# One group's weight sums moved ahead of the feed-forward steps, and ScalarE's high parts one place later

**Profiler page.** One profiled execution on the slowest core, in us unless ns is written; L12 is line 12 of the kernel. 1 busy time (PEld: TensorE's weight loads), 2 busy tenths in 40 slices (PEclk: granted clock), 3 DMA queues, 4 the chain that ended last, 5 costly groups with the idle time before them and its releaser, 6 DMA issues.

```text
span 1408.8 us, 25852 instructions
## 1 busy us (share of the span) xinstructions
PE 1369.1 (97%) x10477; PEld 1332.5 (95%) x10477; DVE 1032.7 (73%) x1407; ACT 744.1 (53%) x1063; POOL 315.4 (22%) x264
## 2 busy tenths in 40 slices
PE   7999999999999999999999999999999999999997
PEld 7899999998899899979989999999999999999996
DVE  5729999886533555632798688888988888798884
ACT  7562254439532433422557465563857657584763
POOL 6746494215523212104510111010000000000000
PEclk9999999999999999999999999999999999999997
DMA  9948595544776643496558898889695555556642
GB/s 346 281 155 193 151 173 165 112 150 106 211 233 160 229 123 70 122 368 204 159 195 267 230 243 235 274 230 295 212 327 186 183 180 180 185 189 213 197 152 61
DMA packets 142613, 279.87 MB, mean 199 GB/s; under 512 B 17240, under 2 KB 33944, under 8 KB 140832
## 3 DMA queue, kind: packets, MB, share of 16 engines
q1 hardware_dynamic: 122400, 240.97, 52.0%
q0 software_dynamic: 17280, 33.56, 14.7%
q10 hardware_dynamic: 2816, 3.70, 0.8%
HBM read 260.07 MB, written 85.22 MB: 245 GB/s over the span
## 4 chain that ended last, share of the span: by engine, by line
PE 70%; DVE 12%; ACT 6%; DMA 4%; issue 3%; POOL 3%; SPq 1%; DVEq 0%; ACTq 0%; POOLq 0%
PE ps L2302 32%; PE ps L1731 6%; PE ps L1844 6%; DVE ps L2515 6%; PE ps L2138 6%; PE m L2302 6%; PE ps L2243 3%; PE m L1812 2%; PE ps L2172 1%; PE ps L2091 1%; PE m L2051 1%; DMA raw_a<-in_wt 1%; POOL w_split L928 1%; DMA raw_a<-sums 1%; PE ps L2359 1%
## 5 line engine op out<-in xcount | busy, mean ns | idle before, releaser
L928 POOL TENSOR_TENSOR w_split<-w_raw,w_split 128x512 fp32r<-128x512 f32 x114 | 160.7, 1452 | 388.8 <-ACT w_split L1048 388.8
L1844 PE MATMUL ps<-a_op,w_split 128*128 128x344 f32 x1440 | 233.0, 321 | 0.3 <-DVE a_op L2414 0.3
L1844 PEld LDWEIGHTS ps<-a_op,w_split 128*128 128x128 f32 x1440 | 226.6, 188 | 1.0 <-DVE a_op L2414 0.6
L1556 ACT ACTIVATE comb_a<-raw_a 128x1024 fp32r<-128x1024 f32 x148 | 154.1, 1054 | 121.3 <-DMA raw_a<-in_wt 74.3
L2302 PE MATMUL ps<-d_op,comb_a 128*128 128x258 f32 x1512 | 193.6, 285 | 3.1 <-ACT p L1571 2.8
L2302 PE MATMUL ps<-u_op,comb_a 128*128 128x258 f32 x1512 | 190.0, 283 | 5.9 <-DVE d_f L2954 2.4
L2302 PEld LDWEIGHTS ps<-u_op,comb_a 128*128 128x128 f32 x1512 | 184.6, 189 | 8.1 <-issue 3.9
L2302 PEld LDWEIGHTS ps<-d_op,comb_a 128*128 128x128 f32 x1512 | 187.3, 190 | 5.1 <-issue 4.5
L2933 DVE TENSOR_TENSOR comb_a<-raw_a,comb_a 128x1024 fp32r<-128x1024 f32 x148 | 179.6, 1218 | 0.0
L2515 DVE SCALAR_TENSOR_TENSOR ps<-conv_in,par,ps 128x1024 f32<-128x1024 f32 x103 | 133.0, 1291 | 3.3
L1731 PE MATMUL ps<-a_op,w_split 128*128 128x344 f32 x576 | 91.6, 320 | 0.0
(11 more groups left out here) (372 smaller groups left out, 2354.3 us busy)
## 6 DMA issues: line engine op xcount, KB each, us to landing
raw_a<-sums SPq DMA_DIRECT2D x167, 256.0 KB, 3.2
raw_a<-in_wt SPq DMA_DIRECT2D x129, 256.0 KB, 3.1
w_raw<-in_wt SPq DMA_DIRECT2D x59, 512.0 KB, 3.9
sums<-in_wt POOLq DMA_DIRECT2D x24, 1024.0 KB, 11.8
sums<-in_wt SPq DMA_DIRECT2D x12, 1024.0 KB, 9.1
sums<-sums SPq DMA_DIRECT2D x12, 1024.0 KB, 6.6
raw_c<-sums SPq DMA_DIRECT2D x43, 256.0 KB, 3.9
raw_b<-sums SPq DMA_DIRECT2D x42, 256.0 KB, 3.0
```

Of the source, the lines that this page charges most:

```text
L928: gp.tensor_tensor(split(t, slot)[:, 1, part, :], src, split(t, slot)[:, 0, part, :].bitcast(F32), ALU.subtract).then_inc(w_low_done, 1)
L1556: act.activation(pair_of(j)[0][:, 0:n_, 0], pair_of(j)[1][:, 0:n_, 1], ACT.Copy).then_inc(comb_high, 1)
L1844: last = pe.matmul(PS[0][:, b, 0:CB], w_split[:, p % 2, wp, k, :], a_op[:, k, xp, b * CB:(b + 1) * CB], start=(k == 0 and j == 0), stop=(k ...
```

**Old kernel.**

- median of three runs: 1413.93 us (1413.62 to 1416.25)
- profiled execution: its time, its span: 1410.5 us, 1408.8 us
- busy PE, DVE, ACT, POOL: 1369.1 (97%), 1032.7 (73%), 744.1 (53%), 315.4 us (22%)
- mean granted TensorE clock: 0.992
- mean DMA rate: 199 GB/s

**Computes.**

```python
  x = x + W_out [ ConformerConvGroup(h) ; GLAGroup(h) ],  h = RMSNorm(x)
  x = x + CrossAttn(RMSNorm(x), memory K/V)   (4 heads, 256 memory tokens)
  x = x + W_down relu(W_up RMSNorm(x))^2
final RMSNorm.
```

**Modification.** Four edits. (1) `SUM_TIMES` gets six groups that start five tiles apart where five started six apart, so that the seventh group takes the place of the sixth during the attention tiles, and only the eighth is left in `LATE_SUMS`. (2) TensorE's `half_sums` of the second half leave step 0 (between (0,4) and (0,5)) for step 1 (behind (1,1)), into other PSUM banks; `keep_sums` goes from step 0 to step 1, and the wait for it from step 1 to step 2. (3) `square_half(11)` goes from ahead of the steps to behind `add_second(0)`. (4) ScalarE takes its pairs from a new list, `HIGH_PAIRS`, one place later, and makes the first of them ahead of `hidden_top`.

```diff
+HIGH_PAIRS = [(PAIRS[s - 1][-1:] if s else []) + PAIRS[s][:-1] for s in range(LAST_STEP)]
+HIGH_PAIRS[-1] = HIGH_PAIRS[-1] + PAIRS[LAST_STEP - 1][-1:]
...
-SUM_TIMES = [[T_IN - 3 + 6 * g + d for d in (0, 1, 2, 3, 7, 8, 12, 13)] for g in range(5)]
+SUM_TIMES = [[T_IN - 3 + 5 * g + d for d in (0, 1, 2, 3, 7, 8, 12, 13)] for g in range(6)]
...
-LATE_SUMS = {6: ((1, 2, 3, 4), (5, 6, 7, 8), (10, 10, 11, 12), (13, 13, 14, 14), (16, 17, 17, 17), (19, 19, 20, 20)),
+LATE_SUMS = {7: ((1, 2, 3, 4), (5, 6, 7, 8), (10, 11, 12, 13), (14, 15, 17, 18), (20, 20, 21, 21), (22, 23, 24, 25))}
...
-                act.activation(halves2(rstd[:, half_cols(1)]), two_banks(1), ACT.Copy).then_inc(sums_read, 2)
+                act.activation(halves2(rstd[:, half_cols(1)]), two_banks(0), ACT.Copy).then_inc(sums_read, 2)
...
-                pairs = iter(PAIRS[s])
+                pairs = iter(HIGH_PAIRS[s])
...
+                comb_top(next(pairs, N_PAIR))
                 if after_up and p:
                     hidden_top(s - 1, "all")
-                comb_top(next(pairs, N_PAIR))
...
                 comb_top(next(pairs, N_PAIR))
                 if kind == "up":
                     relu_first(s)
-                    if s == 0:
+                    if s == 1:
                         keep_sums()
                     relu_pair(s)
                 for j in pairs:
...
-                if s == 1 and i in (0, 2):
+                if s == 2 and i in (0, 2):
                     pe.wait_ge(sums_read, 11)
...
                         product(s, i)
+                        if s == 1 and i == 1:
+                            wait_c11_read(pe, 0)
+                            pe.wait_ge(c_step, 4)
+                            pe.wait_ge(squares_summed, 19 + XO_HALVES)
+                            half_sums((SETS[0][0], SETS[0][2]), lambda b: acc[:, HT + Q * b:HT + Q * (b + 1)])
...
-                if s == 0:
-                    pe.wait_ge(ps_free, T_SPLIT)
-                    pe.wait_ge(squares_summed, 19 + XO_HALVES)
-                    half_sums((PS[1][:, 0, :], PS[1][:, 1, :]), lambda b: acc[:, HT + Q * b:HT + Q * (b + 1)])
...
             residual_half(11)
-            square_half(11)
             low_pair(3)
...
                 add_second(s)
+                if s == 0:
+                    square_half(11)
```

More of the change, by code:

```diff
@@ L106 @@
 TERMS_AT = (15, 21, 22, 23)
-LATE_SUMS = {6: ((1, 2, 3, 4), (5, 6, 7, 8), (10, 10, 11, 12), (13, 13, 14, 14), (16, 17, 17, 17), (19, 19, 20, 20)),
-             7: ((1, 2, 3, 4), (9, 10, 11, 12), (14, 15, 15, 15), (17, 18, 18, 19), (21, 21, 21, 21), (22, 23, 24, 25))}
+LATE_SUMS = {7: ((1, 2, 3, 4), (5, 6, 7, 8), (10, 11, 12, 13), (14, 15, 17, 18), (20, 20, 21, 21), (22, 23, 24, 25))}
 OLD_LOADS = [4 + sum(t % 2 == r for t in range(T_IN, T_SPLIT)) for r in range(2)] + [4, 4]
```

**Forecast.** TensorE, busy 97% of the span, was taken as the bound. Terms +18.0 - 4.8 + 1.4 - 3.0 = +11.6 us, set on the median of 1413.9, gave 1425 us; range 1411 to 1435.

**Outcome.** Change in run time: +0.65%.

| | before | changed |
|---|---|---|
| median (six runs each) | 1415.45 us (1413.62 to 1416.25) | 1424.74 us (1420.40 to 1425.97) |
| span of the profiled execution | 1408.8 us | 1422.8 us |
| mean granted clock | 0.992 | 0.992 |

The ratio is 1.0065, 95% interval 1.0051 to 1.0079: 0.65% slower. 1425 us was forecast.

The account below looks back on a forecast made before the run.

Parts of the forecast that it names:

- ScalarE's pairs, net: Feed-forward steps: VectorE waits for later high parts in odd up steps, stalling TensorE; +18.0 us after removed waits.
- first scores: First attention scores: keys arrive sooner without the 1 MB copy ahead; gap and slow clock go, -4.8 us.
- GpSimd's extra issue, convolution: Convolution: one more accumulating transfer delays the gate, VectorE's chain and the gap at its end; +1.4 us.
- step 6: Step 6: one pair fewer ahead of the norm, so copy_first(6) starts sooner and the slow clock goes; -3.0 us.
- square sums: Steps 0 and 1: product (0,5) starts 0.85 us earlier, four matmuls cost 0.9 us in step 1; zero net.
- 8.2 us that I let go: Feed-forward steps: eleven short TensorE waits for VectorE, with refill, vanish as ScalarE stops standing at unlanded pairs; 8.2 us.
- copy in front of `hidden_top`: 24 steps: VectorE starts hidden_low 0.2 to 0.7 us later, inside add_c22's slack; priced at nothing.
- lower bound of +14: Low bound for ScalarE's pairs: 3.2 us in five nearly clean groups, nothing in the others; +14 us.
- seventh group's sums: Moving this group out of the steps: keys come sooner, -4.8 us, and GpSimd issues one more transfer, +1.4 us.
- (b): Rival: VectorE catches up inside each group, leaving only the first down step's stall; 1414 us, no change; chance 0.12.
- (c): Rival: the granted clock also drops behind gaps of 1.7 us, 1.3 us more in eight places; 1435 us; chance 0.10.
- Rival (a): Feed-forward steps: waiting later pays, VectorE's wait stays inside its slack (under about 1.1 us lost); 1397.5 us; chance 0.14.

Follow-up runs that it names:

- e3: Changed kernel with ScalarE making one more pair ahead of relu_first in the odd up steps; 1395.98 us, ratio 0.9843 to the kernel before.
- half dose: Changed kernel with one more ScalarE pair ahead of relu_first, only in each group's first odd up step (8g+1); 1405.78 us, ratio 0.9920 to the kernel before.
- f3_order_mended: Kernel before with the fourth edit (ScalarE's pairs one place later) and one more pair ahead of relu_first in odd up steps; 1402.09 us, ratio 0.9927.
- e1_order_only: Kernel before with the fourth edit alone (ScalarE's pairs one place later, the first ahead of hidden_top); 1430.25 us, ratio 1.0072.
- f1_times_only: Kernel before with the first edit alone, the SUM_TIMES and LATE_SUMS tables of the sums' transfers; 1400.74 us, ratio 0.9907.
- f2_keys_only: Kernel before with only tile 49's 1 MB copy and its addition one tile later, so the keys are not behind it; 1409.69 us, ratio 0.9975.

**Why the prediction was right, and where it was not.**

| term | forecast | changed kernel's trace |
|---|---|---|
| ScalarE's pairs, net | +18.0 | +18.5 (1.9 + 16.6) |
| first scores | -4.8 | -3.3 |
| GpSimd's extra issue, convolution | +1.4 | +1.4, by another cause |
| step 6 | -3.0 | -3.9 |
| square sums | 0 | +0.4 |
| end | 0 | +0.5 |
| sum | +11.6 | +13.6 |

Between the medians it is 1424.74 - 1415.45 = 9.3 us. The kernel before came out 1.5 us higher in six runs than in the three that the forecast was set on, and the difference 2.3 us smaller than the 11.6 forecast. That 1425 us was met within 0.3 us is luck; that the change costs about 10 us, and where, is not.

**The pairs.** The walk through step 41 gave 2.3 us of idle time on VectorE; it is 2.32. The stall for product (8g+2,6) was to be 1.3 us; it is 0.4 + 0.9, a part of it already at product 5. For `hidden_low` 1.7 were forecast and 1.6 measured. The gross price, 25.6 + 0.6 us, was tested by taking the cause away: 27.5 us in the trace (e3). It agrees because two errors offset each other. Set against e3 matmul by matmul, the first seven groups cost 2.9 to 3.2 us each, 20.9 together where I had 22.4, and the last one 6.1 us, where I had 3.8. There VectorE's waits are longer, and behind a stall of 1.82 us the clock falls to the lower level. The stall, and the window behind it (columns as above):

```profile
1364.82 0.62 PE L2303 MATMUL m<-d_op,comb_b 128*128 128x258 f32 x3 [1.82 <-DVE d_op L3020]
```

```profile
1365.60:1369.00 3.40, 3.40 (x18) 3.40 (x17) 3.30 (x6) 0.49 (x2) 0.00 (x0) 0.50 0.65 200
```

The half dose shows that the two stalls are linked as I had them, if more weakly. The 8.2 us that I let go with ScalarE's block went: f3_order_mended gains 7.8 us in the steps outside step 6, in one execution. Pricing the copy in front of `hidden_top` at nothing holds in e3, which keeps the copy and has 0.2 us left of each stall. The lower bound of +14 is no sum of its terms, since five groups at 3.2 make 16.0; nothing else hangs on it.

**The seventh group's sums were undervalued as a part.** I priced the edit at -4.8 + 1.4 us, with the waits for late pairs booked under ScalarE's order alone. As a part by itself it is worth 13 us. In the sum this did no harm, because the order had already taken those waits; a reader of the terms would still have thrown away the better half of the change.

**The first scores.** The gap was to vanish; 1.01 us is left, since the keys were issued at 477.49 and ScalarE had them at 482.93, 5.4 us on, where I took 4 to 5. Over the eight other kernels with the copy out of the way the gap is 0 to 1.9 us. Behind the gap the full clock gave 1.5 us in all nine (the next 25 matmuls took 3.07 us against 4.52), of the 1.9 in my sum.

**GpSimd's issue: this step failed.** (The trace has four gate products, the first at 96.04 us; that one and the next, at 120.86, are the second and the third of the prediction and of the section on the change. I count them here as the trace does.) I had the second gate product 1.26 us later, VectorE's chain with it, and a gap of 2.5 us at its end. The gate did come 1.0 us later, counted from the first one (95.31 to 121.16 against 96.04 to 120.86). But in the kernel before GpSimd issues an addition right beside the short instructions of VectorE behind that gate, and with the addition gone from there they got shorter: from the first of them to the next tap 2.65 us in place of 4.64. The kernel before and after, VectorE behind the second gate:

```profile
123.53 3.88 DVE L2526 TENSOR_TENSOR rstd<-conv_smp,par 128x248 f32<-128x248 f32 x1 [0.47 <-POOL conv_smp L889]
```

```profile
123.84 1.42 DVE L2528 TENSOR_TENSOR rstd<-conv_smp,par 128x248 f32<-128x248 f32 x1 [0.36 <-POOL conv_smp L890]
```

What the changed kernel lost at the end of the convolution is the clock behind its gap of 1.54 us. Seven other kernels with the same tables have that gap, 1.56 to 1.58 us, and keep a full clock: -1.2 to +0.4 us. Two with the old tables lose 2.1 and 4.2 us there, with gaps of 2.28 and 2.23 us and the lower clock behind them. Ahead of all these gaps stands a copy of 16 columns on VectorE, which takes 0.17 to 2.40 us from kernel to kernel (last section). The term should have been about zero, with a scatter of some 3 us on either side; its size agreed by chance.

**Step 6.** Right in kind: one pair fewer stands ahead of the norm, and `copy_first(6)` starts at 789.17 in place of 791.46. The forecast's own terms, 1.2 us of gap and 1.2 of slow matmuls, make 2.4 and not 3.0. The gap is 0.1 us in the changed kernel and 0.4 to 2.9 in others with the new list, as the pair ahead of the norm lands; so 3.9 us is one draw.

**Rivals (b) and (c).** VectorE did not catch up inside a group: the stalls at product (8g+2,6) are there in all eight, so (b) is out. The falling clock of (c) came once in eight groups, in the last, behind 1.82 us; behind the seven stalls of 1.3 to 1.4 us at `hidden_low` the clock stayed at the upper level (1.00 from 734 to 1350 us).

**Rival (a).** Its mechanism is real, and its condition decided. The Trainium skill, DMA: Bandwidth & Descriptors, section Rules for kernel authors, has one issue early and wait late. For ScalarE's place in the order f3_order_mended bears it out, 0.73% faster, and e1_order_only, with the same later waits, is 0.72% slower. The difference is one copy on the wrong side of the relu instructions, with VectorE right behind it, and VectorE lost 2.3 us there, well over the 1.1 of this rival's condition. Where VectorE loses nothing, the kernel comes out at 0.984 of before, further down than the 1397.5 us that I gave this rival.

**What to carry to other kernels.**

When an engine's work is moved one place later, follow each piece to the instruction that waits for it on the next engine, in every kind of step: all but one of VectorE's 1407 instructions kept their order here, and sixteen places decided the sign. Run the parts of a change by themselves before it is dropped or kept; this one held a gain of 0.9%, one of 0.7% and a fault of 2%, and mending the fault took two lines. Gains that remove the same waits don't add.

**What the runs showed of the hardware.**

A short instruction of VectorE that ran beside one of GpSimd's lasted until GpSimd's had ended. In all twelve traces the product of 128x248 (L2526) takes 0.42 us at the third and the fourth gate, where no instruction of GpSimd runs as it starts. At the first two gates a weight split of GpSimd runs beside it. There it takes 1.41 to 3.98 us in 23 of 24 cases, and in each of them it ends 0.27 to 0.29 us behind the end of a split. In the 24th case, the first gate of `f1_times_only`, the product is through in 0.42 us, and an instruction of 128x8 two places on takes 3.73 us, which takes 0.23 at the third and the fourth gate; it ends 0.03 us behind an instruction of GpSimd's. Where GpSimd issues an accumulating transfer right ahead of the splits, the product takes 3.88 to 3.98 us in all but that one case; where it doesn't, 1.41 to 1.49 us.

The copy of 128x16 ahead of the gap of the convolution (L2591) shows the same. It takes 0.17 us in the two kernels in which it starts between two of GpSimd's sums of taps (L899), and 0.81 to 2.40 us in the ten in which it starts inside one; there it ends 0.03 to 0.04 us behind the end of that sum. The changed kernel:

```profile
215.35 2.39 POOL L900 TENSOR_TENSOR conv_y<-conv_y,tap_terms 128x1024 f32<-128x1024 f32 x1
```

```profile
216.38 1.40 DVE L2593 COPY small<-k_t 128x16 f32<-128x16 f32 x1
```

and `e1_order_only`, where the copy starts 0.04 us behind the start of a sum and lasts as long:

```profile
218.11 2.37 POOL L901 TENSOR_TENSOR conv_y<-conv_y,tap_terms 128x1024 f32<-128x1024 f32 x1
```

```profile
218.15 2.36 DVE L2593 COPY small<-k_t 128x16 f32<-128x16 f32 x1
```

So 0.1 us in the order of two engines' starts decides whether this copy takes 0.17 or 2.4 us. No run isolates the cause; that the ends agree is what the traces show.

And the clock behind a gap did not follow from its length alone. After 1.54 us it fell in the changed kernel, after 1.56 to 1.58 it stayed at the upper level, 2.4 GHz, in seven. After the gap of 2.77 us in step 6 of the kernel before it fell, and after the one of 3.06 us in the same place of `f2_keys_only` it stayed. What the changed kernel has and the seven don't is a further gap of 0.36 us 2.7 us ahead of it, for the instruction of VectorE that follows the copy of 1.40 us:

```profile
219.39 1.13 PE L1813 MATMUL m<-qz,k_t 128*128 128x128 f32 x8 [0.36 <-DVE sc_t L2573]
222.07 2.08 PE L1813 MATMUL m<-qz,k_t 128*128 128x128 f32 x8 [1.54 <-DVE sc_t L2573]
```
